# Gate projection of the DeltaNet readout: a group's norm and gating placed behind the next even chunk's seven-product sums

### What is the reference?

```python
def rms_norm_2(x, g):
    xf = x.astype(F32)
    y = xf * lax.rsqrt(jnp.mean(xf * xf, axis=-1, keepdims=True) + NORM_EPS)
    return (y * g.astype(F32)).astype(x.dtype)

def project(h):
    p = h @ w_in
    ...
    z = p[..., DN_QKV_DIM:DN_QKV_DIM + DN_V_DIM]      # 2048 gate columns
    ...

def readout(o, z):
    bsz_, n = z.shape[:2]
    o = rms_norm_2(jnp.swapaxes(o, 1, 2), norm_g)     # 16 heads of 128
    o = o * jax.nn.silu(z.reshape(bsz_, n, DN_V_HEADS, DN_HEAD_V).astype(F32))
    return o.reshape(bsz_, n, DN_V_DIM).astype(z.dtype) @ w_out
```

### Which lines change?

VectorE no longer does a group's norm and gating right behind the odd chunk's gate, but behind the `dve_seven` of the next even chunk; group 3 has no next chunk and keeps its place. The square of the next group's `o` (L2161) and the even chunk's combination thus come ahead of it in VectorE's order. ScalarE, which waited for the gating before it did anything of an even chunk, now waits only ahead of that chunk's tanh, since the tanh overwrites a tile that the gating reads; its copy of the first product no longer waits for the gating. The arithmetic is the same.

```diff
@@ ScalarE, gate chunks @@
             j, half = divmod(c, 2)
-            if half == 0:
-                act.wait_ge(T["z_ready"], j + 1)
             if c == 0:
+                act.wait_ge(T["z_ready"], 1)
                 for q in range(2):
...
                 act.wait_ge(T["products_read"], item + 1)
+                if half == 0:
+                    act.wait_ge(T["z_ready"], j + 1)
                 act.activation(Z[:, 2 * half:2 * half + 2, :], self.z_raw[:, 2 * half:2 * half + 2, :], ACT.Tanh, scale=0.5)\
                    .then_inc(T["z_tanh"], 1)
@@ VectorE, gate chunks @@
+        def gated(j):
+            o = b["arena"][:, 2048 * j + 8192:2048 * j + 10240]
+            dve.drain()
+            dve.wait_ge(T["l_rinv"], 9 + j)
+            dve.scalar_tensor_tensor(o, o, b["v"]("dn_norm"), self.o_rinv, ALU.mult, ALU.mult)
+            dve.drain()
+            dve.tensor_tensor(o, o, Zf, ALU.mult)
+            dve.drain().then_inc(T["z_ready"], 1)
+
         for c in range(Z_CHUNKS):
...
             else:
                 self.dve_seven(dve, n0 + c, SEVEN1_ITEMS + c - 1,
                                lambda m, s: self.z_raw[:, 2 * half + m, SEQ * s:SEQ * (s + 1)])
+                if half == 0:
+                    gated(j - 1)
                 if c == 4:
                     self.dve_sums_first(dve, self.o[:, 0:8, :], self.o_sums[0])
...
                 dve.tensor_tensor(z, z, self.z_raw[:, 2 * half:2 * half + 2, :], ALU.mult)
-            if half == 1:
-                dve.wait_ge(T["l_rinv"], 9 + j)
-                dve.scalar_tensor_tensor(o, o, b["v"]("dn_norm"), self.o_rinv, ALU.mult, ALU.mult)
-                dve.drain()
-                dve.tensor_tensor(o, o, Zf, ALU.mult)
-                dve.drain().then_inc(T["z_ready"], 1)
+        gated(Z_CHUNKS // 2 - 1)
```

### What does the profiler show before the change?

One profiled execution on the slowest core, in us unless ns is written; L12 is line 12 of the kernel. 1 busy time (PEld: TensorE's weight loads), 2 busy tenths in 40 slices (PEclk: granted clock), 3 DMA queues, 4 the chain that ended last, 5 costly groups with the idle time before them and its releaser, 6 DMA issues.

```text
span 3014.2 us, 37454 instructions
## 1 busy us (share of the span) xinstructions
PE 2867.5 (95%) x14521; PEld 2222.9 (74%) x14521; DVE 1362.3 (45%) x2257; ACT 693.7 (23%) x1384; POOL 659.4 (22%) x513
## 2 busy tenths in 40 slices
PE   7999999999899999999978889999999999998999
PEld 3565488888666888754448889778688886797888
DVE  2236378772135333255567775574545122334000
ACT  1134121210223221133235554220100002321100
POOL 1000054554100000000134442443455440020000
PEclk9999999999999999999999999999999999999999
DMA  7447222222426444534333332222122223111443
GB/s 291 164 167 276 86 84 84 90 92 98 140 84 251 154 153 139 193 143 166 134 83 80 73 81 56 98 70 84 71 96 86 84 84 130 56 43 70 145 147 112
DMA packets 108331, 357.42 MB, mean 119 GB/s; under 512 B 41200, under 2 KB 60400, under 8 KB 69136
## 3 DMA queue, kind: packets, MB, share of 16 engines
q1 hardware_dynamic: 86432, 334.65, 31.4%
q10 hardware_dynamic: 20160, 15.40, 1.6%
q0 software_dynamic: 1584, 5.21, 0.6%
HBM read 344.62 MB, written 10.62 MB: 118 GB/s over the span
## 4 chain that ended last, share of the span: by engine, by line
PE 77%; issue 10%; DVE 5%; ACT 4%; DMA 1%; DVEq 1%; POOLq 0%; POOL 0%; ACTq 0%; SPq 0%
PE psum L2880 29%; PE psum L233 22%; PE psum L358 3%; PE psum L267 3%; PE psum L663 3%; PE psum L2436 2%; PE psum L493 1%; PE psum L520 1%; DMA ring<-in_stream 1%; ACT h_sb L1048 1%; PE psum L1578 1%; PE psum L1560 1%; PE psum L2537 1%; PE psum L505 1%; PE psum L1638 1%
## 5 line engine op out<-in xcount | busy, mean ns | idle before, releaser
L233 PE MATMUL psum<-h_sb,ring 128*128 128x256 f32 (+1 forms) x2400 | 730.4, 465 | 19.8 <-ACT h_sb L1048 16.9
L233 PEld LDWEIGHTS psum<-h_sb,ring 128*128 128x128 f32 x2400 | 459.0, 193 | 279.5 <-issue 227.2
L2880 PE MATMUL psum<-arena,ring 128*128 128x256 f32 x1688 | 383.2, 379 | 0.2 <-DVE arena L2943 0.2
L2880 PEld LDWEIGHTS psum<-arena,ring 128*128 128x128 f32 x1688 | 320.6, 190 | 44.2 <-DVE arena L2943 0.6
L2880 PE MATMUL psum<-arena,c 128*128 128x256 f32 x1080 | 249.0, 379 | 0.0
L233 PE MATMUL psum<-arena,ring 128*128 128x256 f32 x992 | 219.4, 385 | 9.4 <-DVE arena L1018 4.7
L2880 PEld LDWEIGHTS psum<-arena,c 128*128 128x128 f32 x1080 | 205.1, 190 | 29.7 <-issue 1.9
L233 PEld LDWEIGHTS psum<-arena,ring 128*128 128x128 f32 x992 | 191.4, 193 | 37.4 <-DVE arena L1018 5.1
L2895 POOL TENSOR_TENSOR rows<-ring 128x512 f32<-128x512 f32 (+1 forms) x39 | 52.8, 1355 | 555.5 <-DVE arena L2923 334.6
L2028 POOL TENSOR_TENSOR arena<-arena,c 128x512 f32<-128x512 f32 x12 | 17.0, 1437 | 702.5 <-DMA arena<-gsums 702.5
L2880 PE MATMUL psum<-h_sb,ring 128*128 128x256 f32 x688 | 157.3, 382 | 8.6 <-DVE kst L2959 8.6
(11 more groups left out here) (355 smaller groups left out, 4174.2 us busy)
## 6 DMA issues: line engine op xcount, KB each, us to landing
ring<-in_stream SPq DMA_DIRECT2D x302, 1024.0 KB, 4.8
arena<-decays SPq DMA_DIRECT2D x24, 256.0 KB, 4.8
ring<-gsums SPq DMA_DIRECT2D x20, 256.0 KB, 4.1
keys_d<-kst ACTq DMA_DIRECT2D x16, 256.0 KB, 3.8
arena<-gsums SPq DMA_DIRECT2D x12, 256.0 KB, 4.6
x_sb<-in_x ACTq DMA_DIRECT2D x1, 2048.0 KB, 19.2
arena<-in_rpb POOLq DMA_DIRECT2D x32, 64.0 KB, 8.4
keys_d<-c ACTq DMA_DIRECT2D x8, 256.0 KB, 5.4
```

The costliest lines, as they stand in the source:

```text
L233: ins = pe.matmul(out_ap, lhs(k), rhs(k), start=first and k == 0, stop=last and k == nk - 1)
L2880: ins = pe.matmul(dst, self.seven_weights(n, i, k, nk), self.seven_moving(x, sums, i, k, nk), start=first and j == 0 and k == 0, stop=last ...
```

### How long did it take before?

| | before |
|---|---|
| median of 3 runs | 3023.4 us (3022.49 to 3024.37) |
| profiled execution: time, span | 3015.99 us, 3014.2 us |
| TensorE busy over the span | 2867.5 us (95%) |
| VectorE, ScalarE, GpSimd busy | 1362.3, 693.7, 659.4 us (45%, 23%, 22%) |
| chain that ended last | PE 77%, issue 10%, DVE 5%, ACT 4% |
| gate projection with seven products, 1902.7 to 2012.0 us | TensorE busy 100.73 of 109.30 us, VectorE 70.62, ScalarE 35.32, GpSimd 44.39; granted TensorE clock 0.98 |
| output projection behind it, first 84 us | TensorE busy 83.79 of 84.00 us, granted clock 1.00 |

### Faster or slower?

Run time stayed within half a per cent, down by 0.38%.

| | before | after |
|---|---|---|
| median of 6 runs | 3020.01 us (3012.08 to 3024.37) | 3005.37 us (2998.11 to 3011.42) |
| ratio | | 0.9962, 95% interval 0.9947 to 0.9978 |
| profiled execution: time, span | 3015.99, 3014.2 us | 3007.44, 3005.7 us |
| first seven-product matmul to first matmul of the output projection | 109.21 us | 98.34 us |

The kernel is faster by some 0.4%. The ratio on record is 11.5 us of 3020 us, with an interval of 6.6 to 16.0 us; the two medians of the table lie 14.6 us apart. The six runs of before are the three known ahead of the prediction and three later ones.

The account below looks back on a forecast made before the run. TensorE was taken to bound the stage, waiting three times on VectorE's third sum. Gains of 8.6 us of waits and 1.6 us of clock, less 0.5 us new waiting, made 9.7 us: 3013.7 us, between 3010.5 and 3018.5.

Parts of the forecast that it names:

- What bounds the stage: TensorE bounds it, pausing only ahead of chunks 3, 5 and 7 for VectorE's third sum, held up by norm and gating.
- Where the third sum would come: In chunk 2, the sum releasing TensorE at 1933.35 would come at about 1927.5, before the last product ends at 1930.5.
- The size of the waits: Ahead of chunks 3, 5 and 7, three TensorE waits of 2.86 us should go, 8.6 us in all.
- The half clock behind the first pause: Chunk 3's first pair takes 5.27 us against 3.69; if the clock dip belongs to the pause, 1.6 us come back.
- New waiting of 0.5 us: Allowance for moved work delaying third sums of chunks 5 and 7 to 14 to 16 us; TensorE needs about 15.5.
- The other side, contention with GpSimd: Rival: moved operations meet GpSimd's sums, nearly double; chunks 5 and 7 come 3 us late; about 3023 us; no separate chance.
- The time: Whole kernel: 3013.7 us, between 3010.5 and 3018.5; faster by over 0.2% with chance 0.85, within 0.2% 0.12, slower 0.03.

### Why the stage came near its forecast and the time missed

**What bounds the stage: right.** The forecast named TensorE's wait for VectorE's third sum of the even chunk, which frees the PSUM bank that the next chunk's first pair of products needs, and which was held up by the group's norm and gating ahead of it in VectorE's list. This is the main cause of the measured outcome: with the gating behind the sums, the three waits of 2.86 us ahead of chunks 3, 5 and 7 are gone from the trace, and the stage, from the first seven-product matmul to the first matmul of the output projection, is 98.34 us instead of 109.21 us, 10.87 us shorter. Three other kernels bear it out. Moving group 0's gating alone took away one wait of the three. Leaving the second of the gating's two operations out, with the old order, cut each wait by 2.33 us, to 0.53 us. Moving ScalarE's wait alone left all three waits, at a ratio of 1.0001 (0.9982 to 1.0020).

**Where the third sum would come: right to 1 us.** The bank was forecast to come free at about 1927.5 us, ahead of the end of the chunk's last product at 1930.5; the sum that frees it started at 1928.11 and ended at 1928.53. The forecast left out that the square of the next group's `o`, which stays ahead of the sum, moves to where it meets GpSimd: it took 3.35 us instead of 2.29.

**The size of the waits: slightly low.** 8.6 us for three waits was taken from the list of waits. From start to start of TensorE's instructions the stage shows 3.10 us for each wait, 9.3 us in sum (107.63 us with only ScalarE's wait moved, three waits and no slow pair, against 98.34 us after): the list counts from the modelled end of the last matmul, 0.16 us after the next could have started, and the first matmul behind a pause costs 0.07 us more (3.69 us against 3.62 for the pair).

**The half clock behind the first pause: right for this pair of traces, not for every trace with such pauses.** The forecast counted 1.6 us for a first pair of 5.27 us where the others take 3.69. They were there before and are gone after. With group 0's gating alone moved, the slow pair went to chunk 5, behind the first pause left (5.38 us, granted clock down to 0.50 inside the pair, 0.93 over 25 us). But with ScalarE's wait alone moved, three pauses of the same length brought none (3.69 us, granted clock 1.00). So 9.3 us is the part that goes with the pauses in every trace, and the 1.6 us came with them in two traces of three. The Trainium skill's page TensorE: Matmul & The Clock Gate (Part 1: The HAM clock gate) says that half rate is the default which activity releases, and that the number of slow matmuls at a kernel's start differs from run to run of one kernel. The granted clock of 0.50 agrees with half rate; a difference between runs of one kernel fits the 1.6 us, 1.7 us or nothing of equal pauses, but these were three kernels, each traced once.

**New waiting of 0.5 us: it did not come.** The forecast had the third sums of the odd chunks 5 and 7 some 14 to 16 us after the even chunk's last product, against 15.5 us that TensorE needs. Chunk 5's took 14.7 us (from 1958.05 to 1972.72), so the margin was 0.85 us and no wait arose. That the worry was real shows when the moved gating is made 3.35 us longer: TensorE then waited 1.52 us ahead of chunk 6.

**The other side, contention with GpSimd: half right.** The strongest rival was that the moved operations meet GpSimd's weight sums, run at nearly twice their length and eat the gain. They did meet them. VectorE's second gating operation took 3.20 us instead of 2.29, and two of GpSimd's four sums 3.1 us instead of 1.27. In the timeline the two engines take turns: GpSimd's sum starts at 1932.17 and ends at 1935.29, 1.1 us after VectorE's norm ends at 1934.17; VectorE's product ends at 1937.45, 2.2 us behind that; GpSimd's next ends at 1938.59, 1.1 us behind that. The Trainium skill's page SBUF — State Buffer (SBUF: two separate sides) says that VectorE operations with two SBUF inputs and GpSimd operations that read SBUF share a port pair by an exclusive lock, and that the loser waits for the whole instruction; the trace agrees. But the price on VectorE's path was about 0.5 us for the gating, far from the 3 us at each of chunks 5 and 7 that this way needed.

**The time: wrong, in its starting point and its width.** 3013.7 us was forecast as 3023.4 - 9.7, with a range of 3010.5 to 3018.5, and the median came at 3005.37 us. The failed step is the level from which the sum was taken, 3023.4 us, and the width given to it. Three runs of before within 2 us of each other were read as its level, though the profiled execution of the same kernel, known at the time, took 3015.99 us. Three later runs gave 3012.08 to 3017.53 us, and 25 more 3005.61 to 3026.35 us, with a median of 3019.2 us. Of the 8.3 us that the forecast was high, 3.4 us is this level (3023.4 against 3020.01), and 1.2 us the stage (10.9 us in place of 9.7). The last 3.8 us is the difference between the medians' 14.6 us and the 10.9 us of the stage. So the level alone does not save the range: lowered by 3.4 us, its lower end would have been 3007.1 us, still above 3005.37. No source of the 3.8 us was found in the traces: outside the stage the two spans are 3014.2 - 109.21 = 2905.0 us before and 3005.7 - 98.34 = 2907.4 us after, so after has nothing faster there. The ratio on record gives 11.5 us, 0.6 us from the stage's gain, and its interval, 6.6 to 16.0 us, holds 9.7 us as well as 10.9 us: nothing more than the stage's gain is shown.

**Where that spread comes from, as far as the traces tell.** Outside the stage, the six traces differ by up to 4.8 us (2902.6 to 2907.4 us) with no order by kernel. TensorE does the same 14521 matmuls in all six, but outside the stage it is busy for 2764.4 us in the shortest of these rests and 2770.3 us in the longest: the same work took longer, not the waiting. Over whole runs the time goes with the mean granted clock. Of the 25 runs of before, the ten with a mean of 0.977 or less took 3018.05 to 3026.35 us, and the seven with 0.981 or more 3005.61 to 3017.46 us. The six runs of after had means of 0.976 to 0.981, inside the 0.974 to 0.983 of before, so the clocks on record give no reason for the last 3.8 us. One place where the traces differ is the head of the next FFN, behind pauses that the change does not touch. Before:

```profile
2113.49 1.55 PE L331 MATMUL psum<-h_sb,ones 128*128 128x512 f32 x2 [0.97 <-DVE h_sb L459]
2119.40 16.40 PE L233 MATMUL psum<-h_sb,ring 128*128 128x512 f32 x32 [4.37 <-ACT h_sb L1048]
```

after:

```profile
2102.75 2.07 PE L331 MATMUL psum<-h_sb,ones 128*128 128x512 f32 x2 [0.84 <-DVE h_sb L459]
2108.67 15.51 PE L233 MATMUL psum<-h_sb,ring 128*128 128x512 f32 x32 [3.84 <-ACT h_sb L1048]
```

and with only ScalarE's wait moved:

```profile
2109.64 1.12 PE L331 MATMUL psum<-h_sb,ones 128*128 128x512 f32 x2 [0.97 <-DVE h_sb L459]
2114.18 16.16 PE L233 MATMUL psum<-h_sb,ring 128*128 128x512 f32 x32 [3.42 <-ACT h_sb L1048]
```

The same two matmuls take 1.55, 2.07 or 1.12 us and the same 32 matmuls 16.40, 15.51 or 16.16 us. Which places make the spread of 21 us between runs is not shown, since only one execution of each kernel was traced.

### What carries over to other kernels?

When an engine that is 45% busy still stops the one that is 95% busy, look at the order of its list: put the operation that frees a bank or a buffer ahead of work that only the engine itself and a later stage need, move the waits of third engines with it so that no ring of waits closes, and read from the trace how much the next release can bear (here 0.85 us from the sum's end to TensorE's start, of which some 0.7 us can be used). Price such a change by the distance from start to start of the waiting engine's instructions, in the stage. For the time of a long program, do not take three agreeing runs for its level: forecast the difference, and give the time a range as wide as runs of one kernel spread, here some 10 us to either side.

### What did the runs show of the hardware?

- Equal pauses of TensorE (2.85 to 2.87 us) were followed by a first pair of 5.27, 5.38 or 3.69 us; a slow one came at most once in a stage, behind the first pause, and in two of the three traces that had such pauses. Inside a slow pair the granted clock was 0.50 and then 1.00 again. Pauses of 0.53 us (three) and 1.52 us (one) brought none.
- VectorE and GpSimd operations that both read SBUF took turns by whole instructions: 3.12 us for a GpSimd sum that takes 1.27 us alone, 3.20 and 3.35 us for a 128x2048 product or square that takes 2.29 us alone.
- Single-core runs of one kernel spread over 3005.61 to 3026.35 us (25 runs), while three runs together had agreed within 2 us. The ten with a mean granted clock of 0.977 or less took 3018.05 us or more, the seven with 0.981 or more 3017.46 us or less.
